# Which operand of the attention scores holds the zeros, and how heads are paired

## The edit

Heads are paired across the two key groups: pair t holds query heads t and t + 8, so that head j of a pair belongs to key head j, and its 64 channels already lie on the partitions of that key head. The columns of the input projection, the bias, the sinks and the rows of the branch projection are put in that order on the host before the launch. The query tile is then written whole, as one 128-partition operation for each half and part. The zeros stand in the keys: `kz` has one plane for each key head, with the other 64 partitions zero, and the key tile is written in two operations of 64 partitions. All clears of `kz` are at the start. ScalarE runs seven pairs in one loop and one behind it, where it ran two loops of three with one behind each. Two tiles of the start change places in memory.

```diff
-PAIR_STEPS = 25
+PAIR_STEPS = 23
+        x_nat = sb("x_nat", [P, NBLK, D], F32, st)
         mem_nat = sb("mem_nat", [P, 2, D], F32, st)
-        x_nat = sb("x_nat", [P, NBLK, D], F32, st)
...
-        qz_hi = sb("qz_hi", [P, 2, S], F32R, st)
-        qz_lo = sb("qz_lo", [P, 2, S], F32R, st)
-        kT_hi, kT_lo = sb("kT_hi", [P, S], F32R, st), sb("kT_lo", [P, S], F32R, st)
+        q_hi, q_lo = sb("q_hi", [P, S], F32R, st), sb("q_lo", [P, S], F32R, st)
+        kz_hi, kz_lo = sb("kz_hi", [P, 2, S], F32R, st), sb("kz_lo", [P, 2, S], F32R, st)
...
             project(W_Q0, 0, W_Q0)
+            pe.wait_ge(kz_cleared, 2 * KV_HEADS)
...
                     last = split_product(ps_s[:, b % 2, j * 2 * P + 2 * P - width:(j + 1) * 2 * P],
-                                         (qz_hi[:, j, q], qz_lo[:, j, q]),
-                                         (kT_hi[:, lo_key:lo_key + width], kT_lo[:, lo_key:lo_key + width]))
+                                         (q_hi[:, q], q_lo[:, q]),
+                                         (kz_hi[:, j, lo_key:lo_key + width], kz_lo[:, j, lo_key:lo_key + width]))
...
             def k_hi_half(half):
                 wait_half(half, W_K, W_K)
-                copy_hi(kT_hi[:, half_cols(half)], ps_proj[:, half, :]).then_inc(k_hi, 1)
+                for j in range(KV_HEADS):
+                    rows = slice(64 * j, 64 * j + 64)
+                    last = copy_hi(kz_hi[rows, j, half_cols(half)], ps_proj[rows, half, :])
+                last.then_inc(k_hi, 1)
...
-            def q_hi_part(half, w, g):
+            def q_hi_part(half, w):
                 wait_half(half, w, w)
-                for j in range(2):
-                    last = copy_hi(qz_hi[64 * g:64 * g + 64, j, half_cols(half)],
-                                   ps_proj[64 * j:64 * j + 64, half, :], HEAD_DIM ** -0.5)
-                last.then_inc(q_hi, 1)
+                copy_hi(q_hi[:, half_cols(half)], ps_proj[:, half, :], HEAD_DIM ** -0.5).then_inc(q_hi_s, 1)
...
-            for g in range(KV_HEADS):
-                with act.Fori(0, PAIRS_PER_KV - 1) as t4:
-                    pair(g, PAIRS_PER_KV * g + t4)
-                pair((1, None)[g], PAIRS_PER_KV * g + PAIRS_PER_KV - 1)
+            with act.Fori(0, PAIRS - 1) as t:
+                pair(False, t)
+            pair(True, PAIRS - 1)
...
             def k_lo_half(half):
                 dve.wait_ge(k_hi, half + 1)
-                rest(kT_lo[:, half_cols(half)], ps_proj[:, half, :], kT_hi[:, half_cols(half)]).then_inc(proj_free[half], 1)
+                for j in range(KV_HEADS):
+                    rows = slice(64 * j, 64 * j + 64)
+                    last = rest(kz_lo[rows, j, half_cols(half)], ps_proj[rows, half, :], kz_hi[rows, j, half_cols(half)])
+                    if j == 0:
+                        steps.tick(last)
+                last.then_inc(proj_free[half], 1)
...
-            for part in (qz_hi, qz_lo):
-                v.memset(f32(part[64:128, :, :]), 0.0).then_inc(q_cleared, 1)
+            for part in (kz_hi, kz_lo):
+                for j in range(KV_HEADS):
+                    other = slice(64 - 64 * j, 128 - 64 * j)
+                    v.memset(f32(part[other, j, :]), 0.0).then_inc(kz_cleared, 1)
...
-            def q_lo_part(half, g):
-                for jj in range(2):
-                    rows, src = slice(64 * g, 64 * g + 64), slice(64 * jj, 64 * jj + 64)
-                    last = rest(qz_lo[rows, jj, half_cols(half)], ps_proj[src, half, :],
-                                qz_hi[rows, jj, half_cols(half)], HEAD_DIM ** -0.5)
-                    if jj == 0:
-                        steps.tick(last)
-                last.then_inc(proj_free[half], 1)
+            def q_lo_part(half):
+                rest(q_lo[:, half_cols(half)], ps_proj[:, half, :], q_hi[:, half_cols(half)],
+                     HEAD_DIM ** -0.5).then_inc(proj_free[half], 1)
...
-                            src = ps_o[64 * g:64 * g + 64, c % 2, :].rearrange("p (b h q) -> p b h q", b=2, h=2)[:, :, j, :]
+                            src = ps_o[64 * j:64 * j + 64, c % 2, :].rearrange("p (b h q) -> p b h q", b=2, h=2)[:, :, j, :]
...
-                    if 1 <= b <= 4 and g_next is not None and g_next != g:
-
-                        part, jj = (qz_hi, qz_lo)[b % 2], (b - 1) // 2
-                        v.memset(f32(part[0:64, jj, :]), 0.0).then_inc(q_cleared, 1)
-                    elif b in (6, 7, 8):
+                    if b in (6, 7, 8):
                         some(1)
```

More of the change, by code:

```diff
@@ L234, in build @@
         scores_seen = sem("scores_seen")
-        q_hi, q_cleared = sem("q_hi"), sem("q_cleared")
+        q_hi_s, kz_cleared = sem("q_hi_s"), sem("kz_cleared")
         negmax_ready, exp_done = sem("negmax_ready"), sem("exp_done")
@@ L859, in _, with pair @@
                     nc.scalar.activation(th_a[:, half, :], ps_proj[:, half, :], ACT.Sigmoid).then_inc(proj_free[half], 1)
-            def q_hi_part(half, w, g):
+            def q_hi_part(half, w):
                 wait_half(half, w, w)
-                for j in range(2):
-                    last = copy_hi(qz_hi[64 * g:64 * g + 64, j, half_cols(half)],
-                                   ps_proj[64 * j:64 * j + 64, half, :], HEAD_DIM ** -0.5)
-                last.then_inc(q_hi, 1)
+                copy_hi(q_hi[:, half_cols(half)], ps_proj[:, half, :], HEAD_DIM ** -0.5).then_inc(q_hi_s, 1)
             hi_part(W_ZQ, 1, W_ZQ // 2)
-            act.wait_ge(q_cleared, 2)
             for half in range(2):
-                q_hi_part(half, W_Q0, 0)
+                q_hi_part(half, W_Q0)
             def qm_hi_part(i, half, w, full):
                 wait_half(half, w, full)
-                copy_hi(qm_hi[:, i, half_cols(half)], ps_proj[:, half, :], MEM ** -0.5).then_inc(q_hi, 1)
-            def pair(g_next, t):
+                copy_hi(qm_hi[:, i, half_cols(half)], ps_proj[:, half, :], MEM ** -0.5).then_inc(q_hi_s, 1)
+            def pair(last_pair, t):
                 w = W_ZQ + 2 * t
                 def next_q(half):
-                    if g_next is None:
+                    if last_pair:
                         qm_hi_part(0, half, w + 1, w + 1)
                     else:
-                        q_hi_part(half, w + 1, g_next)
+                        q_hi_part(half, w + 1)
                 def block_exp(b):
@@ L940, in pair @@
                     if b == 4:
-                        if g_next == 1 and isinstance(t, int):
-                            act.wait_ge(q_cleared, 6)
                         next_q(0)
                 next_q(1)
-            for g in range(KV_HEADS):
-                with act.Fori(0, PAIRS_PER_KV - 1) as t4:
-                    pair(g, PAIRS_PER_KV * g + t4)
-                pair((1, None)[g], PAIRS_PER_KV * g + PAIRS_PER_KV - 1)
+            with act.Fori(0, PAIRS - 1) as t:
+                pair(False, t)
+            pair(True, PAIRS - 1)
             def mem_kv(w, n, t_use):
@@ L1249, in _, with pair @@
                 del todo[:part]
-            def q_lo_part(half, g):
-                for jj in range(2):
-                    rows, src = slice(64 * g, 64 * g + 64), slice(64 * jj, 64 * jj + 64)
-                    last = rest(qz_lo[rows, jj, half_cols(half)], ps_proj[src, half, :],
-                                qz_hi[rows, jj, half_cols(half)], HEAD_DIM ** -0.5)
-                    if jj == 0:
-                        steps.tick(last)
-                last.then_inc(proj_free[half], 1)
+            def q_lo_part(half):
+                rest(q_lo[:, half_cols(half)], ps_proj[:, half, :], q_hi[:, half_cols(half)],
+                     HEAD_DIM ** -0.5).then_inc(proj_free[half], 1)
             def qm_lo_part(i, half, n):
-                dve.wait_ge(q_hi, n + 1)
+                dve.wait_ge(q_hi_s, n + 1)
                 rest(qm_lo[:, i, half_cols(half)], ps_proj[:, half, :], qm_hi[:, i, half_cols(half)],
                      MEM ** -0.5).then_inc(proj_free[half], 1)
-            def pair(g, g_next, t, todo):
+            def pair(last_pair, t, todo):
                 w = W_ZQ + 2 * t
                 def next_q(half):
-                    if g_next is None:
+                    if last_pair:
                         qm_lo_part(0, half, 2 * PAIRS + half)
                     else:
-                        dve.wait_ge(q_hi, 2 * t + 3 + half)
-                        q_lo_part(half, g_next)
+                        dve.wait_ge(q_hi_s, 2 * t + 3 + half)
+                        q_lo_part(half)
                 def some(n):
@@ L1385, in _ @@
             for half in range(2):
-                dve.wait_ge(q_hi, half + 1)
-                q_lo_part(half, 0)
+                dve.wait_ge(q_hi_s, half + 1)
+                q_lo_part(half)
             for g in range(KV_HEADS):
@@ L1393, in _ @@
                 for t4 in steps.loop(PAIRS_PER_KV - 1, PAIR_STEPS + per):
-                    pair(g, g, PAIRS_PER_KV * g + t4, [(3 + g, before + per * t4 + i) for i in range(per)])
```

(17 more changed lines are left out.)

## What the kernel has to compute

```python
# 16 query heads of 64, 2 key heads; query head h uses key head h // 8
qb = q.reshape(B, nb, 128, 2, 8, 64)             # block, query, key head, group, dim
kb, vb = band(k), band(v)                        # each block sees itself and the block before
s = einsum('bnqkgd,bnjkd->bnkgqj', qb, kb) * 64 ** -0.5 + bias    # bias by distance and head
s = where(mask, s, -1e30)
p = softmax(concatenate([s, sink], -1))[..., :-1]                 # one learned sink for each head
o = einsum('bnkgqj,bnjkd->bnqkgd', p, vb)
o_a = o.reshape(B, S, 1024) * silu(z_a)
```

## Baseline

| | before |
|---|---|
| time, median of 3 runs | 1623.19 us |
| span of the profiled execution | 1620.3 us |
| TensorE busy | 1517.5 us, 94% |
| VectorE busy | 887.9 us, 55% |
| ScalarE busy | 527.4 us, 33% |
| chain that ended last | TensorE 56%, VectorE 28%, issue 9%, ScalarE 4% |

### Profiler output for the unedited kernel

One profiled execution on the slowest core, in us unless ns is written; L12 is line 12 of the kernel. 1 busy time (PEld: TensorE's weight loads), 2 busy tenths in 40 slices (PEclk: granted clock), 3 DMA queues, 4 the chain that ended last, 5 costly groups with the idle time before them and its releaser, 6 DMA issues.

```text
span 1620.3 us, 20663 instructions
## 1 busy us (share of the span) xinstructions
PE 1517.5 (94%) x7427; PEld 1254.4 (77%) x7427; DVE 887.9 (55%) x1319; ACT 527.4 (33%) x990; POOL 345.2 (21%) x150
## 2 busy tenths in 40 slices
PE   4999996999999989898989999999999999999897
PEld 3788885888778877777778778888788887888786
DVE  4379998777877778889896651000311113111532
ACT  5433332565455522332333442111311113111321
POOL 2122221111111131223231112212122212122410
PEclk9999998999999999999999999999999999999999
DMA  5311120111111121212121213111231113111232
GB/s 166 99 52 39 52 58 26 46 46 51 40 52 45 39 77 42 74 56 78 52 91 53 65 39 104 39 52 52 87 108 51 40 39 104 52 52 45 85 123 98
DMA packets 140998, 103.97 MB, mean 64 GB/s; under 512 B 3242, under 2 KB 132354, under 8 KB 140961
## 3 DMA queue, kind: packets, MB, share of 16 engines
q1 hardware_dynamic: 139520, 98.62, 19.8%
q0 software_dynamic: 1440, 4.87, 0.9%
HBM read 90.88 MB, written 14.70 MB: 65 GB/s over the span
## 4 chain that ended last, share of the span: by engine, by line
PE 56%; DVE 28%; issue 9%; ACT 4%; DMA 1%; DVEq 1%; SPq 0%; ACTq 0%; POOL 0%
PE ps_proj L459 29%; PE ps_proj L466 15%; DVE conv L1161 14%; DVE late_tiles L1161 4%; PE ps_t L487 2%; PE ps_s L440 1%; PE ps_s L442 1%; PE ps_s L441 1%; PE ps_o L440 1%; PE ps_o L442 1%; PE ps_o L441 1%; DVE qz_lo L1137 1%; ACT prob L893 1%; DVE oT_lo L1583 1%; DVE prob L1296 1%
## 5 line engine op out<-in xcount | busy, mean ns | idle before, releaser
L414 POOL TENSOR_TENSOR w_lo<-raw,w_hi 128x1024 fp32r<-128x1024 f32 x122 | 316.7, 2596 | 1175.5 <-ACT w_hi L768 1175.4
L459 PE MATMUL ps_proj<-hT_hi,w_hi 128*128 128x512 f32 x1312 | 520.6, 397 | 28.6 <-DVE qz_lo L1137 14.9
L459 PE MATMUL ps_proj<-hT_lo,w_hi 128*128 128x512 f32 x1312 | 520.1, 396 | 0.0
L466 PE MATMUL ps_proj<-hT_hi,w_lo 128*128 128x512 f32 x1312 | 341.5, 393 | 0.0
L459 PEld LDWEIGHTS ps_proj<-hT_hi,w_hi 128*128 128x128 f32 x1312 | 248.6, 190 | 81.2 <-issue 28.0
L459 PEld LDWEIGHTS ps_proj<-hT_lo,w_hi 128*128 128x128 f32 x1312 | 248.5, 189 | 46.0 <-issue 0.2
L1161 DVE SCALAR_TENSOR_TENSOR conv<-conv,taps 128x1024 f32<-128x1024 f32 x180 | 277.8, 1543 | 6.8 <-DVE late_tiles L1161 1.6
L466 PEld LDWEIGHTS ps_proj<-hT_hi,w_lo 128*128 128x128 f32 x1312 | 240.4, 188 | 45.7 <-issue 0.5
L768 ACT ACTIVATE w_hi<-raw 128x1024 fp32r<-128x1024 f32 x122 | 128.8, 1056 | 230.4 <-PE ps_proj L466 213.7
L1572 DVE TENSOR_TENSOR conv<-ps_proj,conv 128x512 f32<-128x512 f32 x32 | 22.2, 692 | 277.2 <-PE ps_proj L466 277.2
L459 PE MATMUL ps_proj<-oT_hi,w_hi 128*128 128x512 f32 x384 | 151.1, 393 | 3.8 <-DVE oT_lo L1583 3.8
(11 more groups left out here) (201 smaller groups left out, 1837.6 us busy)
## 6 DMA issues: line engine op xcount, KB each, us to landing
raw<-in_w_in SPq DMA_DIRECT2D x82, 512.0 KB, 3.8
raw<-in_w_branch SPq DMA_DIRECT2D x24, 512.0 KB, 3.4
raw<-in_w_mem_kv SPq DMA_DIRECT2D x16, 512.0 KB, 3.9
o_raw<-o_scratch SPq DMA_DIRECT2D x16, 512.0 KB, 5.9
x_nat<-in_x SPq DMA_DIRECT2D x8, 512.0 KB, 9.2
o_scratch<-sz_a SPq DMA_DIRECT2D x8, 512.0 KB, 3.1
o_scratch<-sz_m SPq DMA_DIRECT2D x4, 1024.0 KB, 4.1
raw<-in_w_out SPq DMA_DIRECT2D x8, 512.0 KB, 3.2
```

The lines of the kernel that those rows point to most:

```text
L414: nc.gpsimd.tensor_tensor(w_lo[:, p, :, :].rearrange("p k n -> p (k n)"), raw[:, p, :], f32(w_hi[:, p, :, :]).rearrange("p k n -> p (k n)" ...
L459: mm(dst, w_hi[:, p, k, :], src[part][:, k, col], start=(k == 0 and part == 0), stop=False)
L466: last = mm(dst, w_lo[:, p, k, :], src[0][:, k, col], start=False, stop=(k == KD - 1))
```

## A guess before measuring

The prediction took VectorE as the limit between key projection and first query tile, and TensorE through the head pairs. Its terms, +1.3 - 0.7 - 4.1 - 1.8 = -5.3 us, gave 1617.9 us, range 1613.5 to 1621.5.

## Timing with the edit

The kernel now needs 0.6% less time.

The changed kernel took 1613.26 us (median of 4 runs, 1610.51 to 1615.76) against 1623.45 us for the kernel before (4 runs): a ratio of 0.994, 95% interval 0.9926 to 0.9954, so 10.2 us less.

A forecast was written before the change was run, and what follows sets the result against it.

The forecast's parts named there:

- At the first query tile the VectorE part, 0.7 us, comes off the long wait: At the first query tile, TensorE's 14.9 us wait for VectorE's convolution taps was to shrink by 0.7 us.
- About 0.6 + 0.7 = 1.3 us is added: At the key tile's second half, two 64-partition operations on ScalarE then VectorE were to add about 1.3 us.
- without a gap: Between key projection and first query tile, VectorE was said to add convolution taps without pause, TensorE then waiting 14.9 us.
- So 4.1 us is what can come back: At the other seven query tiles, TensorE's waits for VectorE's rest, 4.1 us in all, were what could be regained.
- The second half is ready about 1.3 us sooner: At each query tile, one ScalarE copy and one VectorE rest per half were to save about 1.3 us.
- ScalarE's shorter copy: At each query tile half, ScalarE's copy was to fall from two operations of about 0.6 us to one.
- 1.8 us back: In the fourth pair, dropping four 912 ns VectorE clears was to return 1.8 us of TensorE's wait for turned probabilities.
- The way to the other side: In the pairs, removed waits only uncover the 4.9 us wait for ScalarE's normalised probabilities, which grows as much: 1624.5 us.
- The prediction's share of 97% busy TensorE in the pairs: Through the eight head pairs TensorE was taken as the limit, busy some 97% of the time, with short waits.

## Looking back

### Why the prediction was right in its direction and short in its size

The measured gain is 10.2 us where 5.3 us were forecast; the 1613.26 us lie 0.24 us below the lower end of the stated range, 1613.5 us. Compared matmul by matmul, the gain is 9.7 us. The 4.4 us that the forecast sum lacks are 0.3 us that it charged too much at the key tile, 1.1 us at the score starts, 1.4 us at the clears, and some 1.5 us in small steps for which it had no term.

The main cause of the outcome is the query tile's one piece, 7.0 us in the head pairs and 0.7 us at the first query tile. With it put back into two pieces on both engines, and all else of the change kept, the head pairs took 276.99 us against 270.04 us and the whole kernel 1624.16 us, as long as the kernel before beside it (1624.33 us, ratio 0.9996). By the matmul starts 1.8 us of the gain should have stayed in that run, so that much of its time is not explained. The second cause is that no clears stand in the fourth pair: without them alone the kernel before took 1619.9 against 1624.33 us, and its head pairs took 276.57 against 279.79 us.

- **"At the first query tile the VectorE part, 0.7 us, comes off the long wait": right.** The stretch shrank from 19.46 to 18.75 us.
- **"About 0.6 + 0.7 = 1.3 us is added" at the key tile: right in kind.** The next tile's second half started 1.0 us later, and most of it reached the first query tile 210 us on: with the key in one piece TensorE was 1.08 us earlier at the key and 1.02 us earlier there. VectorE's adding was not "without a gap", as the prediction has it: it began with a wait of 15 us, but what it waited for came later by as much. Once TensorE went on, 0.46 us of the difference went again: the kernel that resumed later had fewer matmuls to do before the granted clock rose from 0.5, at 270.2 us in the one and 270.4 us in the other.
- **"So 4.1 us is what can come back": the main step that failed.** The forecast took the listed idle time as an upper bound. It counted the idle time that the profile lists at seven score starts. The gaps between matmul starts there were 0.82 to 1.09 us against a usual spacing of 0.23 us, 5.2 us in excess. A listed wait begins only where the drawn end of the last matmul lies, 0.39 us after its start, while the next could have started 0.23 us after it, so each of the seven was short by 0.16 us. The Trainium skill says in "Perfetto Trace Analysis", section "Tensor Engine Instruction (MATMUL, LD_WEIGHTS)", that the end of a matmul is estimated and not observed; the trace agrees, as 0.39 us is drawn for matmuls that follow each other at 0.23 us.
- **"The second half is ready about 1.3 us sooner": the steps were added, and one of them is hidden.** VectorE reaches the rest after 0.87 us of other products, when the copy is long done, so it was ready 0.7 us sooner. With VectorE's rest alone in two pieces, all seven gaps were back at 0.94 us, and with ScalarE's copy alone none was.
- **ScalarE's shorter copy: its gain was looked for in the wrong place.** It put the weights' copy, and with it GpSimd's subtraction, earlier by 0.6 us, and so shortened the time that a VectorE operation of 0.16 us is held by it. With that copy alone in two pieces the head pairs took 3.0 us longer. On top of the query's rest in two pieces it added only 0.9 us, so of the 7.0 us the copy has 0.9 to 3.0 us and the rest 4.0 to 6.1 us, by which is put back first. The prediction had no term for this. The hold on `neg_max` does not explain the 1.5 us or so of small steps between the kernel before and the changed one: it was held at two pairs before (0.95 us) and at five after (1.0 us). Those steps go with the query tile's pieces, for with both engines' pieces back the pairs lost 2.0 us beyond the 5.0 us at the score starts; by which wait stays open.
- **"1.8 us back" for the clears in the fourth pair: too small.** The kernel before lost 3.2 us by them, net of 0.5 us given back behind. The clears are 3.6 us of VectorE, and they shifted the scaling of the probabilities under GpSimd's subtraction, where its 0.61 us became 2.60 us. The listed waits of TensorE show only what was left of that in idle time.
- **The way to the other side, that the waits in the pairs would turn into a wait for the normalised probabilities: it did not happen.** That wait went from 4.9 to 4.6 us. A pair's scores start the chain that ends in the probabilities, so both moved together. (The prediction's share of 97% busy TensorE in the pairs was 265.4 of 277 us, 96%; nothing hung on it.)

Added up from the runs: +1.0 (key), -0.7 (first query tile), -9.8 (head pairs: 7.0 by the query tile's pieces, 3.2 by the clears, of which some 0.4 us is counted twice), so -9.5 us; the times give -10.2 us. The remaining 0.7 us is within what executions of one kernel differ by.

### What to carry to other kernels

Where TensorE waits between matmuls, count the gap between starts minus the usual spacing, not the idle time that is listed: with short waits the list leaves out a good part, here a fifth. Along a chain over several engines, look in each engine's queue for what it does just before its step; a step that is done while the next engine is still busy costs nothing there, but it moves all that stands behind it in its own queue. And before adding or taking away an operation on VectorE, look at which operations fall beside GpSimd's: a shift of half a microsecond can stretch or free one by more than its own length.

### What the runs showed of the hardware

- **VectorE and GpSimd hold each other up.** A VectorE operation with both inputs in SBUF that begins inside GpSimd's subtraction is held until that ends: `neg_max` of 128x2 elements took 0.16, 0.79, 1.00 or 1.60 us by how far the subtraction had come, and ended with it; a tap operation of 128x1024, 1.28 us elsewhere, took 2.30 us in the kernel before from 427.47 us on, 1.08 us of it behind the subtraction. The other way round, a subtraction that began 0.54 us before the end of a tap operation took 2.81 instead of 2.40 us (changed kernel, 421.18 us). The scaling of 128x256 elements by a scalar took 0.35 us or, beside it, 2.45 us. A rest read from PSUM with one SBUF input was not held: without the clears, `pt_lo` took its usual 0.69 us inside the subtraction (409.49 us in 409.06 to 411.48 us). The Trainium skill has this in "SBUF — State Buffer", section "Who interferes with whom": an instruction with two SBUF inputs, or a scalar operation that uses both ports, shares a port pair with GpSimd, and the one that comes second waits for the whole of the other. The trace agrees in these cases.
- **Clears beside GpSimd mostly cost nothing, and once went with 0.90 us.** At the start of each of the eight profiled executions clears of 0.91 or 1.77 us ran inside a subtraction that had begun 0.15 us or more before them, and it took its usual 2.36 us. In the fourth pair of the kernel before the two began within 0.03 us of each other, and the subtraction took 3.31 us, against 2.42 us without the clears. Whether the clear did that is not shown.
- **Some 2 us of a run are the clock's.** In the two traces of the changed kernel the matmuls of 128x512 follow each other at 0.43 us from 32 to 35.6 us, and from there at 0.23 us in the first trace, but at 0.43 us until 39.8 us in the second, which makes that one 1.7 us later from there on. The trace's first record of the granted clock, at its full level, begins at 34.8 us in the one and at 40.2 us in the other. Near 1510 us the granted clock was at its lower level for 6.83 us in the first and for 3.41 us in the second, which gives back 1.5 us. In the head pairs, between the two places, every start of the second trace lies 1.7 to 1.9 us behind that of the first. So for effects of 1 us the matmul starts of one trace say more than the medians of four runs.
